# A Fourier product with summed weight rows and one difference tile on one Trainium2 core

### What does this kernel compute?

```python
def fourier_mix(h):                       # L = 256 tokens, 8 groups of 256 features
    hg = h.astype(F32).reshape(B, L, FNET_GROUPS, FNET_GROUP_DIM)
    return jnp.fft.fftn(hg, axes=(1, 3)).real.reshape(B, L, D)

h_lat = modulate(rms_norm(x, norm_g[i, 0]), sh1, sc1)
y_lat = fourier_mix(h_lat) @ fnet_w_out[slot]            # w_fnet, 2048 x 2048
x = x + g1 * rms_norm(y_lat, norm_g[i, 1])
x = x + g2 * rms_norm(sqrelu_mlp(modulate(rms_norm(x, norm_g[i, 2]), sh2, sc2), w_mlp_in[i], w_mlp_out[i]), norm_g[i, 3])
```

### What does the change do?

Row d and row 256 - d of a group meet the same activations apart from a sign of the sine part. The changed kernel loads both row blocks, adds them on VectorE (`added`), and multiplies the summed rows with both token tiles (`both_half`). The other row block is multiplied by twice the sine part once, into one difference tile of 128 rows (`back_half`); ScalarE copies that tile, and VectorE adds it to token tile 0 and subtracts it from token tile 1 (`both_parts`). For this the rows of token tile 0 are held in reversed order: X goes through DRAM at the start of the stage and once more at the end of the kernel. Feature frequency 0 has products of its own (`zero_at`, `zero_part`). The sums and differences of feature halves (`UV`) go. The w_mod operations of the Fourier product move to steps of the layers (`MOD_MORE`).

```diff
+MOD_MORE = ({62, 63, 77, 84, 97, 98, 128, 139, 140, 141}, {21, 61, 62, 63, 77, 84, 97, 98})
...
-            if (18 <= s < 139 and s not in HEAVY or l and s in (3, 6, 7)) and l * LH + s < BY_TOKEN[0] - 3:
+            if (18 <= s < 139 and s not in HEAVY or s in MOD_MORE[l] or l and s in (3, 6, 7)) and l * LH + s < BY_TOKEN[0] - 3:
                 yield l * LH + s
-    for s in range(1, 22):
-        if s % 8:
-            yield FN_H + s
...
+FN_SLOTS = (0, 1, 2, 3, 4, 5, 0, 1, 2, 3, 0, 1, 4, 5, 2, 3)
+SLOT = [u % RAW for u in range(FN_H // 2)] + list(FN_SLOTS) + [u % RAW for u in range(ML_H // 2, END_H // 2)]
...
+            if FN_H <= step < ML_H and step % 2 == 0:
+                act.wait_ge(both_added, fourier_unit(step) + 1)
...
-            for n in range(4):
-                for i in range(4):
-                    u = FN_H // 2 + 4 * n + i
-                    rows_of = w_fnet[1024 * (i // 2):1024 * (i // 2) + 1024, 512 * n:512 * (n + 1)]
-                    load_unit(sp, u, slot(u, 4, 512), rows_of.rearrange("(g p j) n -> j p g n", p=P, j=2)[i % 2])
-                    load_mods(2 * u - MOD_LEAD)
+            sp.wait_ge(x_new, 2 + 2)
+            sp.dma_start(as_stored[:, :], X[:, 0, :]).then_inc(x_in[0], 16)
+            by_group = w_fnet.rearrange("(g r) n -> r g n", r=2 * P)
+            for i in range(16):
+                u = FN_H // 2 + i
+                if i == 4:
+
+                    sp.wait_ge(half_used, FN_H)
+                if i == 2:
+                    sp.wait_ge(x_in[0], 32)
+                    sp.dma_start(by_quarter(turned[1:, :]), by_quarter(as_stored[P - 1:0:-1, :])).then_inc(x_in[0], 16)
+                if i == 5:
+
+                    sp.wait_ge(pow_set, 6)
+                    for c in range(3):
+                        sp.dma_start(zero_raw[32 * c:32 * c + 8, :], by_group[0]).then_inc(vec_in, 16)
+                    sp.wait_ge(token_done, 2)
+                    sp.wait_ge(x_in[0], 48)
+                    sp.dma_start(X[1:, 0, :], turned[1:, :]).then_inc(x_in[0], 16)
+                    sp.wait_ge(f_lo, MIXED_N[3])
+                two, cols = slice(2 * (i % 4), 2 * (i % 4) + 2), slice(512 * (i // 4), 512 * (i // 4) + 512)
+                load_unit(sp, u, slot(u, 4, 512)[0:64, 0:2, :], by_group[65:P + 1, two, cols])
+                sp.dma_start(slot(u, 4, 512)[64:, 0:2, :], by_group[1:65, two, cols]).then_inc(raw_in[SLOT[u]], 16)
+                for g in range(2):
+                    sp.dma_start(slot(u, 4, 512)[:, 2 + g, :], by_group[P:, two.start + g, cols].rearrange(
+                        "(a q) n -> a q n", a=2)[:, ::-1, :]).then_inc(raw_in[SLOT[u]], 16)
+                load_mods(2 * u - MOD_LEAD)
...
-                sp.dma_start(out[t * P:(t + 1) * P, c], X[:, t, c]).then_inc(stored, 16)
-            sp.wait_ge(stored, 16 * (len(ends) + len(BY_PE)))
+                if t == 0:
+                    sp.dma_start(last_rows[:, c], X[:, 0, c]).then_inc(x_in[0], 16)
+                    if i == len(LAST) - 1:
+                        sp.wait_ge(x_in[0], 64 + 16 * len(LAST))
+                        sp.dma_start(by_quarter(out[1:P, :]), by_quarter(last_rows[P - 1:0:-1, :])).then_inc(stored, 16)
+                        sp.dma_start(out[0:1, :], last_rows[0:1, :]).then_inc(stored, 16)
+                else:
+                    sp.dma_start(out[P:2 * P, c], X[:, 1, c]).then_inc(stored, 16)
+            sp.wait_ge(stored, 16 * (2 + len(BY_DVE) + len(BY_PE)))
...
+            def back_copied(n):
+                if n < 3:
+                    act.wait_ge(half_used, FN_H + 8 * n + 8)
+                else:
+                    act.wait_ge(token_done, 3)
+                if n >= 2:
+                    act.wait_ge(both_out_of, n - 1)
+                nc.scalar.activation(back[:, n % 2, :], bank(7 - 4 * (n % 2) - (n + 1) % 2)[:, :], ACT.Copy).then_inc(back_out, 1)
+
             for s in range(32):
-                if FN_H + s + AHEAD < ML_H and s >= 2:
+                if s and FN_H + s + AHEAD < ML_H:
                     split_hi(act, FN_H + s + AHEAD)
                 if s and s % 8 == 0:
+                    back_copied(s // 8 - 1)
+                if s > 8 and s % 8 == 1:
                     n = s // 8 - 1
-                    act.wait_ge(half_used, FN_H + s)
-                    row_squares([acc[n % 2][:, t * 512:(t + 1) * 512] for t in range(MT)], n)
+                    act.wait_ge(both_out_of, n + 1)
+                    row_squares([otok[:, t, n * 512:(n + 1) * 512] for t in range(MT)], n)
                     act.wait_ge(row_sq, 2 * (4 * DEPTH + n) + 2)
                     act.sem_inc(acc_act, 1)
+            back_copied(3)
...
+            def added(i):
+
+                u = FN_H // 2 + i
+                dve.wait_ge(raw_in[SLOT[u]], 16 * TURN[u])
+                tt(raw[SLOT[u]][:, 0:1024], raw[SLOT[u]][:, 0:1024], raw[SLOT[u]][:, 1024:], ALU.add).then_inc(both_added, 1)
...
+            def both_parts(n):
+                dve.wait_ge(back_out, n + 1)
+                c = slice(n * 512, (n + 1) * 512)
+                tt(otok[:, 0, c], bank(4 - 3 * (n % 2)), back[:, n % 2, :], ALU.add)
+                tt(otok[:, 1, c], bank(5 - 3 * (n % 2)), back[:, n % 2, :], ALU.subtract).then_inc(both_out_of, 1)
+
+            def both_scaled(n):
+                c = slice(n * 512, (n + 1) * 512)
+                if n == 0:
+                    dve.wait_ge(row_in[0], 16)
+                dve.wait_ge(both_out_of, n + 1)
+                dve.wait_ge(row_sq, 2 * (4 * DEPTH + n) + 2)
+                for t in range(MT):
+                    w = tt(otok[:, t, c], otok[:, t, c], rowb[:, c], ALU.mult)
+                w.then_inc(acc_dve, 1)
+
             for s in range(32):
-                mod_added(FN_H + s)
-                if FN_H + s + AHEAD < ML_H and s >= 2:
+                if s % 2 == 0 and s // 2 + 2 < 16:
+                    added(s // 2 + 2)
+                if s and FN_H + s + AHEAD < ML_H:
                     split_lo(dve, FN_H + s + AHEAD)
-                mod_step(FN_H + s)
+                if s == 2:
+                    dve.wait_ge(f_hi, MIXED_N[3] + 2)
+                    tt(zero_w[64:96, :], zero_raw[64:96, :], zero_w[64:96, :].bitcast(F32), ALU.subtract).then_inc(f_lo, 1)
                 if s and s % 8 == 0:
-                    i = s // 8 - 1
-                    if i == 0:
-                        dve.wait_ge(row_in[0], 16)
-                    scaled_rows(acc[i % 2], rowb, i, 2 * (4 * DEPTH + i)).then_inc(acc_dve, 1)
-            dve.wait_ge(acc_dve, DVE0 + 3)
+                    both_parts(s // 8 - 1)
+                if s > 8 and s % 8 == 2:
+                    both_scaled(s // 8 - 1)
+            dve.wait_ge(x_in[0], 64)
             for t in range(MT):
                 if t:
                     split_lo(dve, ML_H)
-                token_residual(1, t, acc[1], rowb)
+                    dve.wait_ge(half_used, ML_H)
+                else:
+                    dve.wait_ge(token_done, 4)
+                    dve.wait_ge(back_out, 4)
+                tt(zlast[:, t, :], bank(1 + t), back[:, 1, :], ALU.subtract if t else ALU.add).then_inc(both_out_of, 1)
+                dve.wait_ge(both_out_of, 3 + t + 1)
+                token_residual(1, t, zlast, rowb)
...
+            even, odd = slice(0, P + 1), slice(P + 1, SEQ)
+            pe.wait_ge(sel_set, 2)
+            for i in range(4):
+                pe.wait_ge(ab_val, 2 * i + 2)
+                for j in range(2):
+                    o = bank(i)[:, j * SEQ:(j + 1) * SEQ]
+                    for a in range(2):
+                        mm(o[:, even], feature_dft[:, a, 0, :], AB[:, 4 * i + 2 * j + a, even], j == 0 and a == 0, False)
+                        w = mm(o[:, odd], feature_dft[:, a, 1, :], AB[:, 4 * i + 2 * j + a, odd], False, a == 1)
+                w.then_inc(f_ps, 1)
+            pe.wait_ge(pow_set, 5)
             for g in range(KT // 2):
-                pe.wait_ge(ab_two, g + 1)
-                for j in range(2):
-                    o = bank(g)[:, j * SEQ:(j + 1) * SEQ]
-                    mm(o[:, even], feature_dft[:, 0, j:SEQ:2], UV[:, fourier_tiles(g).start + 4 * j, even], j == 0, False)
-                    w = mm(o[:, odd], feature_dft[:, 1, j:SEQ:2], UV[:, fourier_tiles(g).start + 4 * j, odd], False, j == 1)
-                w.then_inc(f_ps, 1)
-            for s in range(24):
-                n = s // 8
-                step = FN_H + s
-                if step in MOD_SUM:
-                    pe.wait_ge(f_pq, KT // 2)
-                    mod_sums(MOD_SUM[step], M[3][:, MODCOL:])
-                if s % 8 == 0:
-                    if n < 2:
-                        pe.wait_ge(f_pq, 2 * n + 2)
-                    else:
-                        pe.wait_ge(acc_act, ACT0 + n - 1)
-                        pe.wait_ge(acc_dve, DVE0 + n - 1)
-                if s < 8:
-                    pe.wait_ge(f_lo, 4 * (s // 4) + 2 * (s % 2) + 2)
```

(204 more changed lines are left out.)

80 lines of the change are left out of this document (42 added, 38 removed).

### Where does the old version spend its time?

How to read it: one execution, slowest core, us unless ns; L and a number is a source line. 1 busy time by engine, 2 the same in 40 slices (tenths; PEclk the granted TensorE clock), 3 DMA queues, 4 the chain that set the end, 5 groups by cost and what they waited for, 6 DMA issues and landing times.

```text
span 1668.7 us, 22311 instructions
## 1 busy us (share of the span) xinstructions
PE 1660.4 (100%) x8954; PEld 1435.3 (86%) x8954; DVE 1192.3 (71%) x1298; ACT 857.1 (51%) x1215; POOL 24.8 (1%) x42
## 2 busy tenths in 40 slices
PE   9999999999999999999999999999999999999998
PEld 8899888888989988888888888888888888888886
DVE  6888778887878777788688678776655556546655
ACT  7676656444646655544464554434443344334443
POOL 0000000000100000000000000000000000000000
PEclk9999999999999999999999999999999999999999
DMA  9688787997778777799649478887555655666553
GB/s 335 209 296 273 241 267 241 320 364 274 242 254 289 245 238 261 231 352 364 222 154 355 148 235 293 295 285 250 180 190 188 199 180 200 213 190 190 188 202 127
DMA packets 218679, 408.15 MB, mean 245 GB/s; under 512 B 9392, under 2 KB 87888, under 8 KB 217808
## 3 DMA queue, kind: packets, MB, share of 16 engines
q1 hardware_dynamic: 216496, 403.50, 71.3%
q10 hardware_dynamic: 2080, 3.22, 0.5%
HBM read 404.58 MB, written 2.11 MB: 244 GB/s over the span
## 4 chain that ended last, share of the span: by engine, by line
PE 95%; DVE 2%; issue 1%; DMA 1%; ACT 1%; POOL 0%; SPq 0%; POOLq 0%; ACTq 0%; DVEq 0%
PE banks L479 94%; DMA X<-in_x 1%; PE banks L1732 1%; DVE wlo L475 1%; PE banks L1694 0%; DMA raw<-in_w_mk 0%; ACT whi L468 0%; DVE msq L1103 0%; PE banks L1703 0%; DVE X L1145 0%; DVE xn L1417 0%; PE banks L1890 0%; DVE sinT L1121 0%; POOL sc L690 0%; DVE meml L1127 0%
## 5 line engine op out<-in xcount | busy, mean ns | idle before, releaser
L475 DVE TENSOR_TENSOR wlo<-raw,whi 128x1024 fp32r<-128x1024 f32 (+2 forms) x561 | 663.9, 1189 | 372.1 <-ACT whi L468 369.2
L468 ACT ACTIVATE whi<-raw 128x1024 fp32r<-128x1024 f32 (+2 forms) x561 | 573.1, 1030 | 571.1 <-PE banks L479 520.0
L479 PE MATMUL banks<-H,whi 128*128 128x512 f32 x2048 | 659.5, 398 | 0.7 <-DVE H L1103 0.7
L479 PEld LDWEIGHTS banks<-H,wlo 128*128 128x128 f32 x2048 | 384.9, 188 | 88.5
L479 PE MATMUL banks<-whi,Y 128*128 128x512 f32 x1472 | 455.6, 389 | 0.0
L479 PE MATMUL banks<-H,wlo 128*128 128x256 f32 x2048 | 402.7, 278 | 0.0
L479 PEld LDWEIGHTS banks<-whi,Y 128*128 128x128 f32 x1472 | 276.3, 188 | 57.4
L479 PEld LDWEIGHTS banks<-H,whi 128*128 128x128 f32 x2048 | 317.1, 189 | 1.7 <-issue 0.8
L479 PE MATMUL banks<-wlo,Y 128*128 128x512 f32 x768 | 298.8, 389 | 0.0
L1184 DVE SCALAR_TENSOR_TENSOR modacc<-modw,cvx,modacc 128x1024 f32<-128x1024 f32 x188 | 240.5, 1279 | 12.3 <-DMA modw<-in_w_mod 12.3
L479 PEld LDWEIGHTS banks<-wlo,Y 128*128 128x128 f32 x768 | 144.2, 188 | 29.9
(11 more groups left out here) (232 smaller groups left out, 1343.4 us busy)
## 6 DMA issues: line engine op xcount, KB each, us to landing
modw<-in_w_mod SPq DMA_DIRECT2D x192, 512.0 KB, 6.4
raw<-in_w_in SPq DMA_DIRECT2D x72, 1024.0 KB, 5.4
raw<-in_w_mlp_in SPq DMA_DIRECT2D x64, 1024.0 KB, 5.5
raw<-in_w_mlp_out SPq DMA_DIRECT2D x64, 1024.0 KB, 5.0
raw<-in_w_o SPq DMA_DIRECT2D x32, 1024.0 KB, 6.9
raw<-in_w_fnet SPq DMA_DIRECT2D x16, 1024.0 KB, 7.1
raw<-in_w_mv SPq DMA_DIRECT2D x7, 1024.0 KB, 6.7
raw<-in_w_mk SPq DMA_DIRECT2D x6, 1024.0 KB, 6.2
```

The source lines that it names most:

```text
L468: nc.scalar.activation(hi_part(step, n), raw[u % RAW][:, (step % 2) * n:(step % 2) * n + n], ACT.Copy).then_inc(hi_ready, 1)
L475: nc.vector.tensor_tensor(wlo[u % RAW][:, part], raw[u % RAW][:, part], hi_part(step, n).bitcast(F32), ALU.subtract).then_inc(lo_ready, 1)
L479: return nc.tensor.matmul(o, a, b, start=start, stop=stop, skip_group_check=True)
```

### What were the times without the change?

| | |
|---|---|
| Time, median of 3 runs | 1670.87 us (1670.21 to 1671.13) |
| Profiled execution, first to last instruction (its span) | 1668.7 us |
| TensorE busy | 1660.4 us (100%), granted clock 1.000 |
| VectorE busy | 1192.3 us (71%) |
| ScalarE busy | 857.1 us (51%) |
| Chain that ended last | PE 95%, DVE 2%, issue 1%, DMA 1%, ACT 1% |
| Fourier product in the trace | 855.4 to 942.6 us |
| DMA | 408.15 MB, mean 245 GB/s |

### What did the forecast say?

The prediction took TensorE to bound the kernel in the Fourier product. Its terms, -20.0 + 4.0 + 5 + 1 + 5 + 0.5 = -4.5 us, gave 1666.4 us, predicted as 1666 us, range 1656 to 1675 us.

### Faster or slower?

New time over old: 1.1075, so slower.

The changed kernel took 1849.78 us (median of 4 runs, 1848.99 to 1850.2) against 1670.54 us before: a ratio of 1.1075, with a 95% interval of 1.1061 to 1.1088. It is 179 us slower. The profiled execution has a span of 1848.3 us.

The account below looks back on a forecast made before the run.

Parts of the forecast that it names:

- If TensorE stayed fed: Fourier product: with TensorE fed it would end 16 us earlier; not expected throughout, with VectorE 17.4 against TensorE 16.8 us per block.
- The strongest way to slower: Layers and kernel end: VectorE delays TensorE by whole w_mod operations, reversed stores end after tile 1; 12 us more, 1678 us.
- The matmuls that go (20.0 us): Fourier product: 74 of 96 matmuls left per 512-column block, 88 gone over four blocks, saving 20.0 us.
- Frequency 0 (4.0 us back): Feature transform: 16 multiplications added for frequency 0 to the 32 that took 8.00 us, costing about 4.0 us.
- VectorE and the last block (5 us): Product's last block: all four difference parts are wanted first, so its last split arrives late; 5 us lost.
- w_mod in the layers (1 us): Layers: w_mod operations moved out of the Fourier stage fall into slots formerly free of them; 1 us allowed.
- The gap before the MLP (5 us): Before the MLP: fewer matmuls run beside tile 0's VectorE chain, so tile 1's chain, with its subtraction, begins 5 us late.
- The end (0.5 us): Kernel end: the reversed-order store through DRAM should hide beside tile 1's last product; 0.5 us allowed.

### Why was the prediction wrong?

It forecast 1666 us, somewhat faster, and the kernel took 1849.78 us.

**The main cause, shown.** The changed kernel names its transfers so that few DMA engines carry them. While token tile 0 of X came back from DRAM as 127 rows the DMA share was 0.06 of 16 engines, and while the reversed row block of w_fnet (the turned rows) was loaded as 2 runs of 64 rows it was 0.13: one and two engines. Each 1 MB unit of w_fnet then took 12.75 us, where TensorE needs 4.2 us for it. TensorE waited 142.4 us in the product, and its 296 matmuls kept it busy 96.3 us in place of 67.1 us at the pace before, with a mean granted clock of 0.67. These 142.4 and 29.2 us less the 20.0 us of matmuls saved are about the 151.9 us by which the product grew, and so most of the 179 us. With the turned rows named as 16 runs in place of 2 and nothing else changed the kernel took 1726.01 us, and with 4 runs 1774.18 us; with X turned in 16 column parts and returned as 128 rows, and nothing else changed, it took 1809.78 us; with both spread and the output turned in 16 column parts too it took 1674.31 us, which removes 175.5 of the 179 us (below: all transfers spread). Reversal within a run, packet size and the number of loads per unit were the same where the turned rows were named as 16 runs, so they are not the cause.

The Trainium skill states the rule, in "DMA: Bandwidth & Descriptors", section "Why a DMA increments its semaphore by 16 and not by 1": the slowest dimension of each access pattern that is not of size 1 decides, and a DMA uses "the largest k ≤ 16 that divides both of those dim sizes"; 127 partitions give one engine. By that rule the turned rows used 2 engines, X coming back used 1, and the turning of X and of the output 4. The runs agree: from issue to issue a unit took 12.75 us, 7.7 us and 2.6 us for 2, 4 and 16 runs, and the DMA share was 0.06 with 127 rows, 0.13 with 2 runs and 0.26 with 4.

**The step that failed: "If TensorE stayed fed".** The prediction then looked for what could starve TensorE and named only VectorE. The diff rewrote every load of w_fnet and added the way of X through DRAM, but the sum has no term for the loads: it put them at nothing without a reason, as if a 1 MB unit landed as fast as before. Only its bytes and its row length (2 KB) are the same. The runs showed 12.75 us per unit and 142.4 us of waits in the product. The strongest way to slower that it named had two halves, w_mod operations in the layers and reversed stores that end late, 12 us together. The stores did come late and cost 6.6 us, but neither was the main cause.

**The matmuls that go (20.0 us): right in count, not visible.** The trace holds 296 records in the product where there were 384. With all transfers spread the product took 80.8 us against 87.1 us, a gain of 6.3 us, and not 20, since 10.3 us of waits and 3.4 us of slower running stand in it.

**Frequency 0 (4.0 us back): right.** Its 16 products took 3.7 us. The two transforms as a whole took 14.6 us longer in the changed kernel (36.3 against 21.7 us), in part since VectorE's sum of the first unit waited for its load and TensorE behind it for 7.4 us, and 2.7 us longer with the transfers spread.

**VectorE and the last block (5 us): right in place, too small.** With all transfers spread TensorE waited 8.2 us in the last block, where all four difference parts are wanted first. The longest of these waits, 3.4 us, hung on VectorE and ScalarE, as forecast; part of the others was late data.

**w_mod in the layers (1 us): in line with the forecast.** The layers end 1.4 us later in the changed kernel, 1.0 us later with the transfers spread. That is no more than the spread of the kernel before (1669.71 to 1671.13 us), so it confirms little.

**The gap before the MLP (5 us): right in size, and the mechanism for most of it.** From the end of the product to the first matmul of the MLP it grew from 8.9 to 14.0 us. Tile 0's chain now has 25 matmuls beside it in place of 48, and tile 1's subtraction starts 3.8 us after the last matmul (1114.16 against 1110.4). So tile 1's first normalized columns are ready 11.1 us after the product in place of 6.8, which is 4.3 us. The other 0.9 us was not in the sum: TensorE waited 2.2 us for tile 0 before it began its own work in the gap, and ran that work slower (the 17 matmuls without a use took 5.66 us in place of 4.14, at a mean granted clock of 0.70), so that it came to tile 1's columns late. That the total is the forecast 5 us is in part luck.

**The end (0.5 us): wrong, by the same cause.** From the MLP's start to the end the changed kernel took 723.9 us against 717.3. It took 723.9 us too with only the turned rows spread, and 717.3 with the output turned in 16 parts as well and the rest of the end as changed. The store did not hide while it was turned in 4 parts.

So without the narrow transfers the sum would still have missed: spans of 1668.7 us before and 1671.2 us with everything spread, 2.5 us slower where -4.5 us were forecast. The terms were 20.0 us of matmuls saved against 2.7 us in the transforms, 13.7 us of waits and slower running in the product, 5.1 us in the gap and 1.0 us in the layers.

### What carries over to other kernels?

When a diff touches a DMA pattern, price the transfer anew from its outermost count on both sides, not from bytes and row length: 2, 4 or 127 there can cost more than any arithmetic that the change saves: here 179 us, against 20.0 us of matmuls saved. In the profile the sign is TensorE idle, the DMA share near one, two or four sixteenths, and the issuing queue itself slow: an issue of 5 to 6 us where others took 0.6 us was a queue held up by its transfers. And when work shrinks on TensorE, look at what ran beside it: the chain of tile 0 had been hidden by the very matmuls that were saved.

### What did the runs show of the hardware?

One DMA engine moved 21 to 27 GB/s here. X came back in rows of 8 KB at 27 GB/s, at a DMA share of 0.06 (one engine); the turned rows of 2 KB moved at 51 GB/s on two engines and 93 GB/s on four (shares 0.13 and 0.26), 26 and 23 each; and in the MLP 286 GB/s at a share of 0.85 make 21 each. The Trainium skill gives about 27 GiB/s per engine, which is 29 GB/s ("DMA: Bandwidth & Descriptors", section "Specifications"); the measurements are lower.

A narrow transfer also delayed the wide ones behind it: with the turned rows spread but X still coming back as 127 rows, TensorE waited 32.63 us for a w_fnet unit that was itself spread.

The waits cost clock as well. TensorE in the changed kernel, in order of time, just after a wait of 9.34 us and then later in the same block:

```profile
1092.50 0.63 PE L508 MATMUL banks<-wlo,H 128*128 128x512 f32 x1
1092.92 1.05 PE L508 MATMUL banks<-whi,H 128*128 128x512 f32 x2
...
1101.83 0.39 PE L508 MATMUL banks<-wlo,H 128*128 128x512 f32 x1
1102.06 0.61 PE L508 MATMUL banks<-whi,H 128*128 128x512 f32 x2
```

The starts lie 0.42 us apart at first and 0.23 us later, the lower and the upper of the two levels (1.2 and 2.4 GHz). Over the product the mean granted clock was 0.67, where it was 1.00 in the kernel before.
